# Attention units: the row maximum ahead of the projections' evictions, and 13 slots for value tiles instead of 11

## The chip, the cores and the metric

One Trainium2 chip, eight NeuronCores. All eight run the same program on their own share of the data, without talking to each other. The metric is the device time of the slowest core for one execution, in microseconds. Each core has a matrix engine (TensorE, PE in the profile), a vector engine (VectorE, DVE), an activation engine (ScalarE, ACT), GpSimd (POOL) and a queue of its own for transfers (SyncE, SP). They run their instruction streams in order and wait for each other through semaphores. TensorE writes to PSUM, eight banks of 512 float32 per partition.

## The reference, cut to what matters

The model has four layers; layers 0 and 2 are gated convolutions, layers 1 and 3 are attention. The change lies in the attention layers. Per sequence:

```python
q, k, v, z = na_project(h, na_w_in[j])          # one matrix product, four parts
s_loc = einsum('bjqhd,brjkhd->bhjqrk', q*scale, k_blk) + bias     # 8 x 32 neighbours, masked
s_ctx = einsum('bjqhd,blhd->bhjql', q*scale, k_ctx)               # 512 cached context keys
p = softmax(concatenate([s_loc, s_ctx]))
o = einsum(p_loc, v_blk) + einsum(p_ctx, v_ctx)
out = (o * silu(z)) @ na_w_out[j]
x = x + gate * out
```

A grid of 32 rows by 64 columns is split in two halves with some rows of overlap, one to a core; each core also has two prompt sequences of 256 tokens whose queries see only the prompt's own keys.

## The kernel before, in words

Every core handles 1616 grid tokens at first (fewer in later layers) and 512 prompt tokens, with the model dimension in eight chunks of 128 partitions. A generator, `Rota.order()`, writes one list of steps; each of the five engine programs walks that list and issues only what is its own in each step. So the order of steps in the list is the order of instructions in every queue, and a step that comes earlier in the list comes earlier on each engine that takes part in it.

An attention layer (`na_layer`, L406) runs over eight chunks n of two heads each. A chunk has 23 units in layer 1 and 18 in layer 3: first two prompt units (kind P), then grid units (kind S) of 64 queries for two heads. A unit passes these steps:

- A: TensorE computes its scores into one of two pairs of PSUM banks (banks 0 and 1, or 2 and 3): L1082 (bias), L1083 (neighbours), L1084 (context); L1068 for prompt units. The pair must be free, which the exponential of the unit two earlier does.
- B: VectorE takes the negated row maximum, L1437 (prompt: L1434), into the small tile ST.
- C: ScalarE takes the exponential with the sum of each row, L1294 (prompt: L1290), into one of four bf16 buffers P, and with that frees the banks. It waits for the maximum and for the transpose of the unit four earlier, which read the same P.
- D: VectorE takes the reciprocal (L1443) and scales P (L1448).
- T: SP transposes P by a DMA into one of three sets of PT (L790).
- V: three units later TensorE multiplies with the values (L1098, L1104, L1111) into bank 4.
- E: VectorE multiplies the finished output with the gate (L1460, L1473).

Woven into the units of chunk n are the projections of chunk n+1, the list `fill`: K tiles (`kk`, L1023, cast by VectorE, L1419), V tiles (`v`, L1045, evicted by ScalarE, L1228 or, for a half tile, L1232), Q tiles (`q`, L1034, evicted by ScalarE, L1264), prompt K and V (L1056, evicted by ScalarE, L1273) and the gate's Z tiles (`s`, L1034; ScalarE takes tanh, L1278, then VectorE makes the product, L1424). They use banks 5, 6 and 7 in turn. One item follows the D of each unit until the list is empty, in even chunks after 13 or 14 of the units. In the last chunk the list holds, instead of these, the output projection (L1013) with its residual sums (VectorE, L1411) and the next norm.

Value tiles belong to a pair of chunks. ScalarE evicts them to VN, where each row block rb of four grid rows has two slots of 256 elements; `v_slot` says which. GpSimd then copies the windows that the units need from VN to VW with 16 DMAs for row blocks 0 to 2 (`vwin` part 0) and 16 for the rest (part 1), L883. VN lies behind the gate tile GN in the buffer GT. Row block 3 has slots 4 and 5, as row block 2 does, so its eviction waits until part 0 has landed; there are 11 slots in all.

GpSimd's queue also carries the weight loads of 1 MB (L804), each released by the last matmul that reads its buffer, and the loads of bias and context keys and values for the next chunk (L866 to L868).

Of the kernel before, what the change touches and what calls it, by code (L numbers as in the profile page):

```python
# [7 lines left out]
BF16 = mybir.dt.bfloat16  # L8
# [7 lines left out]
NCH = 8  # L16
GW = 64
XW = 1616
TP = 512
# [9 lines left out]
PG = 1296  # L29
KP = 28 * GW  # L30
UW = 274
GWD = 272
# [142 lines left out]
class Rota:  # L175
# [230 lines left out]
    def na_layer(self, i):  # L406
# [3 lines left out]
        nu = len(pair) * NCH  # L410
        units = []
# [17 lines left out]
        for k in range(2):  # L429
            units[k]["sb"] = self.sbank(k)  # L430
            yield dict(k="A", x=units[k], sb=units[k]["sb"])
        yield dict(k="B", x=units[0], sb=units[0]["sb"])
        yield dict(k="C", x=units[0], sb=units[0]["sb"])
        fill = []
        evac = []
# [1 line left out]
        for k in range(nu):  # L437
            x = units[k]
            if x["first"]:
                yield from [self.item(s) for s in fill]  # L440
                n = x["n"]
                if n + 1 < NCH:
                    fill = self.items(i, n + 1)
                    if i == 1 and n < 6:
                        fill.insert(len(fill) // 2, "ada")
                else:
                    fill = []
                    tail = self.out_na(i, units, len(pair))
                    ready = next(tail)
            if k + 2 < nu:  # L450
                if units[k + 2]["first"]:
                    while fill:
                        s = fill.pop(0)
                        yield self.ada_step() if s == "ada" else self.item(s)
                units[k + 2]["sb"] = self.sbank(k + 2)
                yield dict(k="A", x=units[k + 2], sb=units[k + 2]["sb"])
            if k % len(pair) == LAG + 1 and x["n"] + 1 < NCH:
                yield dict(k="ctx", i=i, n=x["n"] + 1, units=units, npair=len(pair))
            if k + 1 < nu:
                yield dict(k="B", x=units[k + 1], sb=units[k + 1]["sb"])  # L460
                yield dict(k="C", x=units[k + 1], sb=units[k + 1]["sb"])
            yield dict(k="D", x=x)
            for e in evac:
                yield e
                emitted = e["x"]["u"]
            evac = []
            left = len(pair) - 2 - (k % len(pair))
            take = len(fill) if left <= 0 else -(-len(fill) // left)
            for s in [fill.pop(0) for _ in range(take)]:
                yield self.ada_step() if s == "ada" else self.item(s)  # L470
            if x["n"] == NCH - 1:
                got = 0
                while got < 3 and ready is not None and ready["need"] <= emitted:
                    yield from ready["steps"]
                    got += ready["cost"]
                    ready = next(tail, None)
            while sets and (sets[0][-1]["u"] <= x["u"] - LAG or k == nu - 1):
                if k == nu - 1 and sets[0][-1]["u"] == x["u"]:
                    yield dict(k="T", x=x)
                vset = sets.pop(0)  # L480
                if vset[0]["slot"] == 0:
                    for e in evac:
                        yield e
                    evac = []
                    bank = self.bank(4)
                yield dict(k="V", xs=vset, bank=bank)
                if vset[-1]["glast"]:
                    evac.append(dict(k="E", x=vset[-1], bank=bank))
            if k < nu - 1:
                yield dict(k="T", x=x)  # L490
# [52 lines left out]
def build_program(known=None):  # L543
# [40 lines left out]
    with ExitStack() as st:  # L584
# [3 lines left out]
        def sb(name, shape, dt):  # L588
            return st.enter_context(nc.sbuf_tensor(name, list(shape), dt))

        HT = sb("HT", [128, NCH, HW], BF16)
        GTF = sb("GT", [128, NCH * 8 * GWD], BF16)
        GC = GTF[:].rearrange("p (n f t) -> p n f t", n=NCH, f=8)
        GN = GTF[:, 0:NCH * (PG + TP)].rearrange("p (n t) -> p n t", n=NCH)
        VN = GTF[:, NCH * (PG + TP):NCH * (PG + TP) + 11 * 256].rearrange("p (b f) -> p b f", f=256)
        WB = [sb("WB%d" % k, [128, NCH, 512], BF16) for k in range(NWB)]
        T = [sb("T%d" % k, [128, 512], F32) for k in range(NT)]
        SQF = sb("SQ", [128, NCH * 404], BF16)
# [93 lines left out]
            return [(q, min(128, GW * (V_ROWS[i] - 4 * rb - 2 * q))) for q in range(2) if 4 * rb + 2 * q < V_ROWS[i]]  # L692

        def v_slot(rb):
            return 2 * rb if rb < 3 else 2 * rb - 2

        def tile_cols(tiles, ti):
            return tiles[ti] if 0 <= ti < len(tiles) else (PB, TP)
# [423 lines left out]
        def act_program(scalar):  # L1122
            ac = Waiter(scalar, S)
# [4 lines left out]
            for s in steps:  # L1128
                k = s["k"]
# [22 lines left out]
                elif k == "mod" and s["e"] < 3:  # L1152
                    e, ti, c, t = s["e"], s["ti"], s["c"], s["t"]
# [9 lines left out]
                elif k == "glu":  # L1163
                    i, n, ti, t = s["i"], s["n"], s["ti"], s["t"]
# [6 lines left out]
                elif k == "conv" and s["g"] % 2 == 0:  # L1171
                    i, n, g, bank = s["i"], s["n"], s["g"], s["bank"]
# [8 lines left out]
                elif k == "lst":  # L1181
                    i, n = s["i"], s["n"]
# [5 lines left out]
                elif k == "z":  # L1188
                    i, ti, m, bank = s["i"], s["ti"], s["m"], s["bank"]
# [27 lines left out]
                elif k == "v":  # L1217
                    i, n, rb, bank = s["i"], s["n"], s["rb"], s["bank"]
                    d = n // 2
                    ac.wait_ge(("pvv", i, d, rb), ("outdone", i - 1))  # L1220
                    if rb >= 3:
                        ac.wait_ge(("vwin", i, d, 0))
                    elif d > 0:
                        ac.wait_ge(("vwin", i, d - 1, 0), ("vwin", i, d - 1, 1))
                    parts = v_tiles(i, rb)
                    at = v_slot(rb)
# [396 lines left out]
```

## Time and profile before

| | |
|---|---|
| median of 3 runs | 2302.84 us (2300.15 to 2303.81) |
| the profiled execution, its own time | 2315.59 us |
| its span from first to last instruction, slowest core | 2313.7 us |
| the other cores' spans | 2279.9 to 2298.7 us |
| TensorE busy | 1701.9 us, 74% |
| VectorE busy | 1121.7 us, 48% |
| ScalarE busy | 892.9 us, 39% |
| GpSimd busy | 547.7 us, 24% |
| granted TensorE clock, mean | 0.854 |
| chain by engine | PE 40%, DMA 14%, DVE 13%, ACT 11%, issue 11%, POOL 5% |

The profile shows one execution on the slowest core. Busy time is time in which an instruction of the engine runs. The idle time of an engine is put down to whoever released it last. The chain that ended last is followed back from the end of the program, at each step to what released it. Layer 1 has its score units between about 658 and 1255 us of the span, layer 3 between about 1746 and 2260 us. The last chunk of each begins near 1170 and 2154 us.

### The profile page before, as it was taken

What the parts mean: (1) busy time and instruction counts of PE and PEld (TensorE: products, weight loads), DVE (VectorE), ACT (ScalarE), POOL (GpSimd) and SP (SyncE); (2) the same over time, 40 slices, a digit from 0 to 9 for tenths busy, and PEclk for the clock granted to TensorE, in tenths of its full rate; (3) what the DMA queues carried; (4) which work ended last, traced back from release to release, by engine and by line L of the source; (5) the groups of instructions that cost most, each with busy time, mean ns of one, the idle gap of its engine ahead of it and who ended that gap; (6) DMA issues with size and microseconds to landing.
All of it is one profiled execution on the core that took longest, in us unless ns stands there. A gap on an engine that the chain in (4) does not pass through costs nothing.

```text
span 2313.7 us, 37797 instructions; the slowest of 8 cores (2279.9 to 2313.7 us)
## 1 busy us (share of the span) xinstructions
PE 1701.9 (74%) x12064; PEld 1097.2 (47%) x12064; DVE 1121.7 (48%) x2312; ACT 892.9 (39%) x1808; POOL 547.7 (24%) x625
## 2 busy tenths in 40 slices
PE   0563888888787777878776678888867777768755
PEld 0332555556544434445444445566644535444544
DVE  0232222256346656666776322316635666656753
ACT  0340222445344544545544321235434544535321
POOL 0103343323321203004000134442341303131000
PEclk9966888889798988989988698889878888979876
DMA  9304866324457787698765546652445676676543
GB/s 162 121 19 89 160 136 139 115 86 130 100 87 128 133 119 128 111 146 144 116 135 140 156 103 135 148 153 70 119 108 115 118 115 121 113 117 107 107 119 99
DMA packets 427727, 275.85 MB, mean 119 GB/s; under 512 B 329488, under 2 KB 407568, under 8 KB 419856
## 3 DMA queue, kind: packets, MB, share of 16 engines
q1 hardware_dynamic: 351168, 118.85, 27.1%
q0 software_dynamic: 26448, 95.22, 23.2%
q10 hardware_dynamic: 49920, 59.38, 7.7%
q8 instruction: 103, 1.69, 0.3%
q14 instruction: 88, 0.72, 0.1%
HBM read 207.79 MB, written 54.59 MB: 113 GB/s over the span
## 4 chain that ended last, share of the span: by engine, by line
PE 40%; DMA 14%; DVE 13%; ACT 11%; issue 11%; POOL 5%; another core or an unknown queue 3%; SPq 2%; ACTq 1%; DVEq 1%; POOLq 0%
PE PS L952 8%; DMA ARENA<-ARENA 8%; DVE ST L1437 5%; PE PS L1013 5%; PE PS L985 4%; PE PS L1023 3%; PE PS L1034 3%; POOL ARENA L883 3%; PE PS L932 3%; ACT SQ L1141 2%; DMA ud<-ARENA 2%; ACT ARENA L1294 2%; PE PS L1045 2%; DVE ARENA L1411 2%
## 5 line engine op out<-in xcount | busy, mean ns | idle before, releaser
L1294 ACT ACTIVATE ARENA<-PS,ST 128x896 bf16<-128x896 f32 (+1 forms) x296 | 290.9, 983 | 423.6 <-DVE ST L1437 342.4
L1437 DVE TENSOR_REDUCE ST<-PS 128x1 f32<-128x896 f32 (+1 forms) x296 | 313.0, 1057 | 49.0 <-PE PS L1084 46.1
L952 PE MATMUL PS<-HT,WB 128*128 128x400 bf16 (+3 forms) x1152 | 260.1, 389 | 17.1 <-ACT HT L1160 12.7
L1013 PE MATMUL PS<-GT,WB 128*128 128x256 bf16 (+3 forms) x1536 | 241.5, 319 | 12.9 <-DVE GT L1399 7.2
L1082 PE MATMUL PS<-ARENA,IDB 128*128 128x384 bf16 (+1 forms) x296 | 102.8, 347 | 190.9 <-ACT ARENA L1294 146.9
L1034 PE MATMUL PS<-HT,WB 128*128 128x512 bf16 (+1 forms) x896 | 203.1, 373 | 0.0
L1013 PEld LDWEIGHTS PS<-GT,WB 128*128 128x128 bf16 x1536 | 160.6, 107 | 84.5 <-issue 21.6
L883 POOL DMA_DIRECT2D ARENA<-GT x256 | 138.6, 550 | 237.1 <-ACT GT L1228 210.2
L952 PEld LDWEIGHTS PS<-HT,WB 128*128 128x128 bf16 x1152 | 122.5, 108 | 145.8 <-issue 68.6
L1448 DVE TENSOR_SCALAR ARENA<-ARENA,ST 128x896 bf16<-128x896 bf16 (+2 forms) x424 | 160.4, 397 | 36.2 <-DVE ST L1443 1.4
L932 PE MATMUL PS<-ONE,SQ 128*64 128x1 bf16 (+4 forms) x960 | 61.7, 198 | 150.0 <-ACT SQ L1141 150.0
L827 POOL TENSOR_TENSOR ARENA<-ARENA,MK 128x5120 bf16<-128x5120 f32 x16 | 142.1, 8881 | 99.7 <-PE PS L962 53.2
L812 POOL TENSOR_TENSOR RS<-NV,NEGH 64x4 f32<-64x4 f32 (+4 forms) x30 | 30.3, 1011 | 563.4 <-DVE NV L1327 563.4
L1411 DVE SCALAR_TENSOR_TENSOR ARENA<-PS,GATE,ARENA 128x256 f32<-128x256 f32 (+3 forms) x192 | 124.7, 654 | 61.4 <-PE PS L1013 57.1
L1082 PEld LDWEIGHTS PS<-ARENA,IDB 128*128 128x128 bf16 x296 | 30.1, 102 | 246.1 <-issue 240.2
L1169 ACT ACTIVATE T<-PS 128x432 f32<-128x432 f32 (+3 forms) x72 | 38.5, 535 | 270.8 <-PE PS L952 270.8
L1023 PE MATMUL PS<-HT,WB 128*128 128x400 bf16 (+2 forms) x640 | 136.4, 366 | 5.4 <-ACT GT L1228 5.4
L1160 ACT ACTIVATE HT<-T,MODS 128x256 bf16<-128x256 f32 (+4 forms) x192 | 95.6, 560 | 107.9 <-DVE T L1342 107.9
L932 PEld LDWEIGHTS PS<-ONE,SQ 128*64 128x64 bf16 (+4 forms) x960 | 60.0, 164 | 159.3 <-issue 159.3
L985 PE MATMUL PS<-HT,WB 128*128 128x400 bf16 (+2 forms) x768 | 132.6, 339 | 2.4 <-DVE ARENA L1411 1.7
L1034 PEld LDWEIGHTS PS<-HT,WB 128*128 128x128 bf16 x896 | 89.3, 100 | 94.5 <-issue 6.9
L1104 PE MATMUL PS<-ARENA 128*128 128x256 bf16 (+1 forms) x608 | 102.4, 297 | 42.2 <-DMA ARENA<-ARENA 27.7
(99 smaller groups left out, 2731.0 us busy)
## 6 DMA issues: line engine op xcount, KB each, us to landing
WB<-ada_w POOLq DMA_DIRECT2D x24, 1024.0 KB, 10.7
ARENA<-GT POOLq DMA_DIRECT2D x176, 48.0 KB, 3.4
WB<-cab POOLq DMA_DIRECT2D x8, 1024.0 KB, 9.8
WB<-nwa POOLq DMA_DIRECT2D x8, 1024.0 KB, 9.8
WB<-nwb POOLq DMA_DIRECT2D x8, 1024.0 KB, 10.1
ARENA<-tm POOLq DMA_DIRECT2D x16, 480.0 KB, 6.7
ARENA<-xs SPq DMA_DIRECT2D x4, 1616.0 KB, 36.3
ARENA<-xs ACTq DMA_DIRECT2D x4, 1600.0 KB, 11.3
```

The source lines that it names most:

```text
L827: pool.tensor_tensor(out=DGF.rearrange("p (v m) -> p v m", m=16), in0=DWV[n % 2].unsqueeze(2).to_broadcast([128, 320, 16]), in1=MK[:].unsq ...
L883: pool.dma_start(out=VW[d % 2][32 * r:32 * r + 32, y, rb0:rb0 + m, :], in_=VN[p0:p0 + 32, at:at + 2 * m - 1:2, :]).then_inc(*up16("vwin%d" ...
L932: mm = tensor.matmul(PS(bank[0])[0:ns, q:q + 1], lhsT=SQ[:, c, q * ns:(q + 1) * ns], rhs=ONE1[:, 0:1], start=(c == 0), stop=(c == NCH - 1))
L952: mm = tensor.matmul(PS(bank[0])[:, :nt], lhsT=WB[w % NWB][:, c, col0:col0 + 128], rhs=HT[:, c, t0:t0 + nt], start=(c == 0), stop=(c == NC ...
L985: mm = tensor.matmul(PS(bank[0])[:, :nt], lhsT=WB[w % NWB][:, c, (m % 4) * 128:(m % 4 + 1) * 128], rhs=HT[:, c, t0:t0 + nt], start=(c == 0 ...
L1013: mm = tensor.matmul(PS(bank[0])[:, :nt], lhsT=WB[w % NWB][:, n, (m % 4) * 128:(m % 4 + 1) * 128], rhs=rhs, start=(n == 0), stop=(n == NCH ...
L1023: mm = tensor.matmul(PS(bank[0])[:, :nt], lhsT=WB[w % NWB][:, c, (n % 2) * 128:(n % 2) * 128 + 128], rhs=HT[:, c, t0:t0 + nt], start=(c == ...
L1034: mm = tensor.matmul(PS(bank[0])[:, :nt], lhsT=WB[w % NWB][:, c, col0:col0 + 128], rhs=HT[:, c, t0:t0 + nt], start=(c == 0), stop=(c == NC ...
L1294: scalar.activation(out=P[u % 4][:, 0:x["nk"]], in_=ps[:, 0:x["nk"]], func=AF.Exp, bias=STT[u % 4][:, 0:1], scale=1.0, accum_out=STT[u % 4 ...
L1411: vector.scalar_tensor_tensor(out=x, in0=y, scalar=GATE[:, i, gi_of(ti), m:m + 1], in1=x, op0=ALU.mult, op1=ALU.add).then_inc(*up("xu", (" ...
L1437: vector.reduce_max(out=STT[u % 4][:, 0:1], in_=ps[:, 0:x["nk"]], axis=AX.X, negate=True).then_inc(*up("max", ("max", u)))
L1448: vector.tensor_scalar(out=p, in0=p, scalar1=STT[u % 4][:, 8 + q:9 + q], scalar2=None, op0=ALU.mult).then_inc(*up("pn", *([("pn", u)] if q ...
```

## The change

In `na_layer` the maximum B of unit k+2 is put directly behind D of unit k and the finished outputs E, before the fill items that follow unit k. Before, the maximum of unit k+1 stood at the start of iteration k, behind the fill items of iteration k-1. At the start of a layer B of the first two units is issued at once. In the last chunk, too, B now stands ahead of the output projection's steps. C, and so all of ScalarE's order, and the orders of TensorE, GpSimd and SP stay as they are.

The buffer GT grows by 384 elements (768 bytes) in each partition, VN gets 13 slots, and each row block has two slots of its own. The eviction of row block 3 and later no longer waits for part 0 of the same pair; every eviction waits for both parts of the pair before.

```diff
         for k in range(2):
             units[k]["sb"] = self.sbank(k)
             yield dict(k="A", x=units[k], sb=units[k]["sb"])
-        yield dict(k="B", x=units[0], sb=units[0]["sb"])
+        for k in range(2):
+            yield dict(k="B", x=units[k], sb=units[k]["sb"])
         yield dict(k="C", x=units[0], sb=units[0]["sb"])
...
             if k + 1 < nu:
-                yield dict(k="B", x=units[k + 1], sb=units[k + 1]["sb"])
                 yield dict(k="C", x=units[k + 1], sb=units[k + 1]["sb"])
             yield dict(k="D", x=x)
             for e in evac:
                 yield e
                 emitted = e["x"]["u"]
             evac = []
+            if k + 2 < nu:
+                yield dict(k="B", x=units[k + 2], sb=units[k + 2]["sb"])
...
-        GTF = sb("GT", [128, NCH * 8 * GWD], BF16)
-        GC = GTF[:].rearrange("p (n f t) -> p n f t", n=NCH, f=8)
+        GTF = sb("GT", [128, NCH * (PG + TP) + 13 * 256], BF16)
+        GC = GTF[:, 0:NCH * 8 * GWD].rearrange("p (n f t) -> p n f t", n=NCH, f=8)
         GN = GTF[:, 0:NCH * (PG + TP)].rearrange("p (n t) -> p n t", n=NCH)
-        VN = GTF[:, NCH * (PG + TP):NCH * (PG + TP) + 11 * 256].rearrange("p (b f) -> p b f", f=256)
+        VN = GTF[:, NCH * (PG + TP):NCH * (PG + TP) + 13 * 256].rearrange("p (b f) -> p b f", f=256)
...
         def v_slot(rb):
-            return 2 * rb if rb < 3 else 2 * rb - 2
+            return 2 * rb
...
                     ac.wait_ge(("pvv", i, d, rb), ("outdone", i - 1))
-                    if rb >= 3:
-                        ac.wait_ge(("vwin", i, d, 0))
-                    elif d > 0:
+                    if d > 0:
                         ac.wait_ge(("vwin", i, d - 1, 0), ("vwin", i, d - 1, 1))
```

## Rows read from the trace of the kernel before

**Rows 1.** The page's first part: busy time, share of the span, instructions.

```profile
PE 1701.9 (74%) x12064; PEld 1097.2 (47%) x12064; DVE 1121.7 (48%) x2312; ACT 892.9 (39%) x1808; POOL 547.7 (24%) x625
```

**Rows 2.** Windows: stretch, length, busy us of PE, PEld, DVE, ACT, POOL, clock, DMA.

```profile
660.00:1170.00 510.00, 383.27 (x2541) 226.91 (x2542) 334.47 (x699) 249.47 (x565) 85.99 (x154) 0.90 0.76 126
1745.00:2154.00 409.00, 303.67 (x1879) 180.25 (x1877) 263.88 (x547) 200.23 (x454) 82.61 (x149) 0.87 0.67 116
...
260.00:400.00 140.00, 121.01 (x929) 77.78 (x928) 37.31 (x60) 31.55 (x53) 57.73 (x22) 0.84 0.68 142
```

**Rows 3.** Chain that ended last, shares by line, 660:1170, then 1745:2154.

```profile
by line: DMA ARENA<-ARENA 21.8%; issue 13.4%; DVE ST L1437 11.1%; PE PS L1023 5.6%; PE PS L1045 4.8%; ACT ARENA L1294 4.6%; POOL ARENA L883 4.6%; PE PS L1034 3.4%; PE PS L1084 3.2%; PE PS L1082 2.9%; ACT ARENA L1290 2.7%; ACT T L1278 2.6%; 
...
by line: DMA ARENA<-ARENA 12.8%; issue 12.4%; DVE ST L1437 9.0%; PE PS L1023 8.2%; PE PS L1034 7.1%; POOL ARENA L883 5.9%; PE PS L1045 4.7%; ACT ARENA L1294 4.3%; PE PS L1084 3.6%; ACT ARENA L1290 3.4%; PE PS L1082 3.3%; PE PS L1104 2.9%; D
```

**Rows 4.** Waits, whole span: engine, line, releaser: total us, times, longest.

```profile
ACT ARENA L1294 <- DVE ST L1437: 342.4, 171, 8.9
...
ACT ARENA L1294 <- DMA ARENA<-ARENA: 76.3, 26, 11.4
...
ACT GT L1228 <- DMA ARENA<-GT: 64.7, 8, 10.8
```

**Rows 5.** Waits of PE, 660:1170, then 1745:2154.

```profile
PE PS L1082 <- ACT ARENA L1294: 84.8, 55, 8.9
...
PE PS L1082 <- ACT ARENA L1294: 49.1, 36, 6.3
```

**Rows 6.** Timeline, a run of gate products: start us, us, instruction [idle before].

```profile
701.82 0.33 PE L1082 MATMUL PS<-ARENA,IDB 128*128 128x384 bf16 x1
...
705.10 0.32 PE L1082 MATMUL PS<-ARENA,IDB 128*128 128x384 bf16 x1 [0.84 <-ACT ARENA L1294]
...
705.54 0.69 DVE L1424 SCALAR_TENSOR_TENSOR GT<-T,PS 128x512 bf16<-128x512 f32 x1 [1.21 <-ACT T L1278]
...
706.14 1.08 DVE L1437 TENSOR_REDUCE ST<-PS 128x1 f32<-128x896 f32 x1
...
708.62 0.32 PE L1082 MATMUL PS<-ARENA,IDB 128*128 128x384 bf16 x1 [1.12 <-ACT ARENA L1294]
...
708.86 0.44 DVE L1424 SCALAR_TENSOR_TENSOR GT<-T,PS 128x272 bf16<-128x272 f32 x1 [1.00 <-ACT T L1278]
...
709.16 1.89 PE L1034 MATMUL PS<-HT,WB 128*128 128x512 bf16 x8
...
710.85 0.87 DVE L1473 TENSOR_TENSOR GT<-PS,GT 64x256 bf16<-64x256 f32 x2
...
711.69 0.32 PE L1082 MATMUL PS<-ARENA,IDB 128*128 128x384 bf16 x1 [0.65 <-ACT ARENA L1294]
...
715.22 0.32 PE L1082 MATMUL PS<-ARENA,IDB 128*128 128x384 bf16 x1 [2.05 <-ACT ARENA L1294]
```

**Rows 7.** Timeline at the value evictions: three rows of layer 1, one of layer 3.

```profile
744.63 8.71 POOL L883 DMA_DIRECT2D ARENA<-GT  x16 [32.51 <-ACT GT L1228]
...
756.38 1.09 ACT L1228 ACTIVATE GT<-PS 128x512 bf16<-128x512 f32 x2 [6.50 <-DMA ARENA<-GT]
...
758.49 0.32 PE L1082 MATMUL PS<-ARENA,IDB 128*128 128x384 bf16 x1 [3.62 <-ACT ARENA L1294]
...
1827.59 0.48 PE L1082 MATMUL PS<-ARENA,IDB 128*128 128x384 bf16 x1 [5.44 <-ACT ARENA L1294]
```

**Rows 8.** Waits of PE ahead of the units, 600:660, then 1690:1748.

```profile
PE PS L1045 <- ACT GT L1228: 4.2, 1, 4.2
...
PE PS L1023 <- ACT GT L1228: 5.4, 1, 5.4
```

**Rows 9.** Waits of ACT in the last chunks, 1170:1255, then 2154:2260.

```profile
ACT ARENA L1294 <- DVE ST L1437: 27.7, 16, 8.1
...
ACT ARENA L1294 <- DVE ST L1437: 57.2, 15, 7.9
```

**Rows 10.** Windows, a stall in layer 1; the DMA share is the last but one.

```profile
686.00:697.00 11.00, 6.32 (x38) 3.35 (x37) 5.38 (x11) 5.11 (x13) 0.00 (x1) 0.88 1.08 167
```

## What I expect of the change, worked out before it ran

> **What bounds the kernel now.** I read the page's busy shares first. TensorE is busy 74% of the span, VectorE 48%, ScalarE 39% [rows 1], so no engine is full and the time lies in hand-overs. The change touches only the two attention layers, so next I cut the trace into their main stretches, the chunks in which the next chunk's projections are woven between the score units: 660 to 1170 us and 1745 to 2154 us. TensorE is busy 383 of 510 us and 304 of 409 us there, at granted clocks 0.90 and 0.87, and the DMA engines 76% and 67% [rows 2]. Then I read the chain of work that ended last in both. Its largest groups are not matmuls: transposes of the probabilities (DMA ARENA<-ARENA) 21.8% and 12.8%, the maximum L1437 11.1% and 9.0%, and the window copies' issue L883 4.6% and 5.9% [rows 3]. The waits say who stood still: over the whole span ScalarE's exponential waited 342.4 us for the maximum, 76.3 us for transposes, and its value evictions L1228 waited 64.7 us, eight times, for window copies [rows 4]. A wait of ScalarE costs time only as far as TensorE stops for it, so the fifth view is TensorE's: its next scores waited for the exponential 84.8 us and 49.1 us in the main stretches [rows 5]. That idle time, not the 342.4 us, is what the first edit can work on; some of it is the value evictions' and the transposes' fault.
>
> **Part 1, the maximum goes ahead.** Nothing is removed: 328 maxima stay, about 1.08 us each for a 128x896 one [rows 6]. On VectorE the order per unit k was: reciprocal and scaling of k, finished outputs, fill evictions of k, maximum of k+2. Now the last two change places. The maximum needs the scores of k+2, which TensorE issues before the fill's matmuls. Everything that it is moved past is VectorE work: the K casts L1419, the gate products L1424, the modulation sums, and in the last chunk the residual sums and the norm's operations. It issues no DMA and passes no step of SP or GpSimd; ScalarE's order is untouched.
>
> Where the fill is a Q, V or prompt eviction (ScalarE's), VectorE had nothing between and nothing changes. Two kinds matter.
>
> Gate products. In the timeline of a run of four (704 to 716 us) VectorE sat idle 1.00 us until ScalarE's tanh came, made the product, and only then came the maximum (1.08) [rows 6]. TensorE's next scores in that run came after idle times of 0.84, 1.12, 0.65 and 2.05, together 4.66 us [rows 6]. With the maximum ahead, the wait for tanh is covered by it. What is late next is VectorE itself. From the product at 705.54 to the next at 708.86 is 3.32 us, of which 1.00 idle, so 2.32 busy; over the run's four slots, one with a narrow product (0.44, a quarter of a microsecond less) and one pair of output products (0.87), that is 3x2.32 + 2.07 + 0.87 = 9.9 us. The four slots took 13.4 (from 701.82, where the scores before began, to 715.22). So VectorE would allow 3.5 us a run, TensorE 4.66. I take 3.0, since a unit's scores, maximum and exponential still follow each other. The first layer has seven runs of four, the second seven of three: 7x3.0 + 7x2.25 = 37 us. Bounds: 0, if the transposes dictate, and 4.66 for every four, 7x4.66 + 7x3.5 = 57.
>
> K casts (56). Here the cast follows its matmuls directly and TensorE found the exponential ready: I saw hardly any TensorE idle behind them. I take 5 us, between 0 and 56x0.65 = 36 (the smallest of the four idle times above, as if each slot had it).
>
> Last chunks. ScalarE waited 27.7 and 57.2 us for maxima that stand behind the output projection's residual sums [rows 9]. But these slots hold 24 matmuls each, and scaling k+1 still stands behind the same sums. Of 84.9 us I take 8; 0 and 84.9 are the ends, and it lies near the lower one because three groups of eight matmuls already fill most of such a slot on TensorE.
>
> The added wait: VectorE now holds at the head of its queue for the scores of k+2, and behind it are the fill evictions of k. They need matmuls that TensorE issues after those scores, so the wait itself costs them nothing; only the maximum's 1.08 us can delay an eviction, and a projection's eight matmuls take 1.89 [rows 6]. Three PSUM banks in rotation cover the rest. If that cover were gone, a gate product would be late by at most 1.08 us, 49x1.08 = 53 us.
>
> **Part 2, 13 slots.** Value rows 12 to 15 (rb 3) used to be written over those of rb 2, so ScalarE waited until the 16 window copies of part 0 had been issued and had landed. In one case GpSimd issued them from 744.63 on for 8.7 us, ScalarE stood 6.50 us until 756.38, and TensorE's scores at 758.49 came after 3.62 us idle [rows 7]. In the other layer that idle is 5.44 us [rows 7]. Three such chunks in each: 3x3.62 + 3x5.44 = 27 us. Ahead of the first units of a layer, where the projections run alone, TensorE waited 4.2 and 5.4 us for the same evictions [rows 8]. Together 37 us on TensorE, against 64.7 us of ScalarE's [rows 4], which is the upper bound. The waits that remain are for the pair before, whose copies landed a chunk earlier. No DMA is removed, and GpSimd's order stays; part 1's 16 copies can now be issued right behind the context loads. The larger buffer costs 768 bytes a partition and no time.
>
> **What is given back.** The transposes do not get cheaper. Between 686 and 697 us one stall is a DMA matter alone, share 1.08 [rows 10], and the chain has 112 us (0.218x510) and 52 us (0.128x409) of this kind [rows 3]. A weight load is released by a projection's last matmul, so it comes earlier as well, and its transfer is as long as before. The probabilities have four buffers, so each slot shortened by a few tenths shortens the margin before ScalarE waits by about 1 us. ScalarE waited 26 times [rows 4]; with about 16 long enough to matter, that is 16 us. Where the V copies ran, copies, context and weight now come closer together: another 6 us. Sum: 22 us given back. Bounds: 0 and all 87.
>
> The DMA share says why I take so much. The Trainium skill, page "DMA: Bandwidth & Descriptors", section "Issuing engines are not separate DMA queues", says that transfers begun by any engine run on the same 16 DMA engines and interleave. By that rule the transposes on SP's queue have no path of their own past GpSimd's weight loads, and the trace's 1.08 agrees; it speaks against the change's full gain, and by it the 22 us would be nearer to the upper bound.
>
> **The sum.** 37 + 5 + 8 + 37 - 22 = 65 us. The profiled execution took 2315.6 us (span 2313.7), 12.8 more than the median of the runs shown, 2302.84. Against its own time that is 2250.6; as none of the terms hangs on what makes it longer, the median run goes to 2302.8 - 65 = 2238 us.
>
> **Rivals.**
> 1. Transposes take most of it (0.17). For it: they are the largest group of the chain and the share is near one around the loads. Against: between the loads there is slack, 76% and 67% on average. Then 60 of 87 us go: gain 27, 2276 us.
> 2. More than forecast (0.15): VectorE keeps its 3.5 us a run (+6), nothing is given back (+22), the last chunks bring 20 instead of 8 (+12). Gain 105, 2198 us. The clock belongs here too. The attention stretch with 75% of TensorE busy was granted 0.90, while a convolution stretch (260 to 400 us) with 121 of 140 us busy was granted 0.84 [rows 2], so by the rows a denser TensorE is no reason for a higher level between 1.2 and 2.4 GHz. The Trainium skill, "TensorE: Matmul & The Clock Gate", section "Part 1: The HAM clock gate", says the opposite direction: activity releases the throttle. By it fewer gaps would lift 0.89 by some 0.03, 687x0.03/0.89 = 23 us more gain; the rows disagree, and I leave it out of the sum.
> 3. The wait isn't what binds (0.07): TensorE's idle time comes from another releaser with the same date, the bank or the transpose, and the gain is under 5 us, 2300 us.
> 4. Slower (0.04): the denser stretch is granted less clock. TensorE is busy 687 us in the two stretches at about 0.89; a fall by 0.01 costs 7.7 us, so the 65 us are gone at 0.80, and at 0.79 the kernel takes 2302.8 + 12 = 2315 us. The convolution's 0.84 with 86% busy speaks for a fall of half this size at most.
>
> **How the numbers follow.** Forecast 2238 with 0.57, rivals 0.17, 0.15, 0.07, 0.04. The range goes from 2195, just below rival 2, to 2288, above rival 1, and leaves out rivals 3 and 4 and the tail under 2195. About 0.2% (4.6 us) is what a measurement of this kernel can tell from no change. Faster 0.57 + 0.17 + 0.15 = 0.89, same 0.07, slower 0.04.
>
> **What would show it.** ScalarE's wait for L1437 falls from 342 to under 200 us; in runs of gate products the maximum starts before the product and the slot takes 2.5 to 2.9 us instead of 3.3; L1437's share of the chain falls and that of the transposes or matmuls rises; no L1228 waits for ARENA<-GT and TensorE's 3.6 to 5.4 us gaps are gone; ScalarE's wait for transposes rises above 76 us; last chunks change little. I am wrong if TensorE's wait for L1294 falls by much more or less than the 60 us that the terms need, if the last chunks move by tens of us, or if the granted clock of the stretches leaves 0.86 to 0.91.

## Result: 1.6% slower, and the profile after

Over five runs each, interleaved on one chip, the changed kernel took 2346.4 us and the kernel before 2302.8 us: a ratio of 1.016 (95% interval 1.012 to 1.020). In two of the changed kernel's five runs one die ran longer at a lower granted clock, and the ratio leaves them out, as all ratios below do with such runs; the other three took 2341.1 to 2346.4 us. The forecast was 2238, its range 2195 to 2288. In the changed kernel some line numbers are two higher: scores L1084 to L1086, values L1106 and L1113, casts L1025, copies L885, loads L806, transposes L792; L1294, L1424 and L1437 keep theirs. The diffs below show only the deciding lines of each edit. The page of the profiled execution (2341.1 us, core 7):

```profile
span 2339.2 us, 37795 instructions; the slowest of 8 cores (2288.3 to 2339.2 us)
...
PE 1700.3 (73%) x12064; PEld 1100.8 (47%) x12064; DVE 1126.3 (48%) x2312; ACT 895.5 (38%) x1808; POOL 548.0 (23%) x625
...
q1 hardware_dynamic: 351168, 118.85, 30.8%
q0 software_dynamic: 26448, 95.22, 25.0%
```

The engines do the work of [rows 1] in the same busy times. The queues' packets, the same in number, held the 16 DMA engines longer: 30.8% and 25.0% of a longer span, where it was 27.1% and 23.2%. The waits over the whole span (engine, line, releaser: total us, times, longest):

```profile
ACT ARENA L1294 <- DMA ARENA<-ARENA: 228.0, 43, 16.5
ACT ARENA L1294 <- DVE ST L1437: 149.2, 109, 7.6
PE PS L1106 <- DMA ARENA<-ARENA: 101.9, 24, 15.7
```

The last of these in the kernel before:

```profile
PE PS L1104 <- DMA ARENA<-ARENA: 27.7, 9, 10.0
```

TensorE's own wait for a transpose has grown from 27.7 to 101.9 us. Beside [rows 4]: the wait for the maximum fell from 342.4 to 149.2 us, as meant. The wait for a transpose tripled, from 76.3 to 228.0, and with 43 occasions instead of 26 the mean one went from 2.9 to 5.3 us. No value eviction waits for window copies any more. The chain that ended last in 709:1185, as shares and then start, us and piece, of which the five longest stand:

```profile
by line: DMA ARENA<-ARENA 38.3%; PE PS L1036 9.6%; issue 7.2%; PE PS L1047 6.0%; PE PS L1025 5.8%; PE PS L1086 3.4%; PE PS L1106 3.4%; PE PS L1084 3.0%; ACT ARENA L1290 2.5%; DVE ST L1437 2.5%; PE PS L1113 2.4%; PE PS L1085 2.3%; PE PS L105
...
744.54 27.25 DMA ARENA<-ARENA
...
899.06 25.29 DMA ARENA<-ARENA
...
993.72 22.34 DMA ARENA<-ARENA
...
1061.75 28.03 DMA ARENA<-ARENA
...
1156.42 15.45 DMA ARENA<-ARENA
```

The transposes' share rose from 21.8% to 38.3% [rows 3]; in the second attention layer (1768:2181) it rose from 12.8% to 25.5%, with pieces of 20.73, 27.67 and 22.68 us. L1437 went from 11.1% to 2.5%. What was a wait on VectorE has become a few very long waits on DMA. TensorE's wait of its scores for the exponential fell only from 133.9 us in the two main stretches [rows 5] to 104.8, and much of that is now in the long waits. The timeline at the first of them:

```profile
722.59 8.80 POOL L885 DMA_DIRECT2D ARENA<-GT  x16 [32.94 <-ACT GT L1228]
...
731.39 0.59 POOL L868 DMA_DIRECT2D ARENA<-tm  x1
...
735.48 8.66 POOL L885 DMA_DIRECT2D ARENA<-GT  x16 [2.35 <-ACT GT L1232]
...
744.13 0.59 POOL L806 DMA_DIRECT2D WB<-ada_w  x1
...
744.54 30.64 SPq L792 DMA_TRANSPOSE ARENA<-ARENA  x4
...
755.68 1.01 ACT L1294 ACTIVATE ARENA<-PS,ST 128x896 bf16<-128x896 f32 x1 [7.77 <-DMA ARENA<-ARENA]
...
771.22 1.01 ACT L1294 ACTIVATE ARENA<-PS,ST 128x896 bf16<-128x896 f32 x1 [12.97 <-DMA ARENA<-ARENA]
```

GpSimd issues 16 window copies, the context loads, 16 more copies and a 1 MB load within 22 us. In the kernel before this took 26 us, with a pause between the two sets of copies (the first is at 744.63 [rows 7]):

```profile
762.13 8.66 POOL L883 DMA_DIRECT2D ARENA<-GT  x16 [7.13 <-ACT GT L1232]
770.79 0.59 POOL L804 DMA_DIRECT2D WB<-ada_w  x1
```

Where a transpose usually lands some 3 us after its issue, those that SP issued at 733.09, 737.70, 741.22 and 744.54 landed 9.4, 17.9, 29.9 and 27.25 us later. The first of them had landed before the weight load was issued, so the slowing begins with the copies, and the load joins it. ScalarE stands 7.77 and 12.97 us. The windows around it and around a stall of layer 3 (columns as in [rows 2]: the last three are clock, DMA share and GB/s):

```profile
722.00:732.00 10.00, 10.00 (x81) 7.43 (x79) 6.94 (x15) 3.89 (x8) 9.41 (x18) 1.00 0.75 143
732.00:744.00 12.00, 8.09 (x83) 5.28 (x82) 8.32 (x19) 5.26 (x10) 9.65 (x18) 0.99 1.22 137
744.00:750.00 6.00, 5.44 (x21) 2.36 (x20) 4.56 (x8) 1.10 (x2) 0.72 (x2) 0.74 1.35 153
750.00:770.00 20.00, 6.16 (x24) 2.65 (x21) 1.73 (x4) 2.50 (x6) 0.00 (x0) 0.69 1.29 67
...
1913.00:1921.00 8.00, 6.79 (x45) 3.70 (x43) 6.45 (x14) 4.98 (x9) 1.60 (x3) 1.00 0.93 174
1921.00:1947.00 26.00, 3.42 (x16) 1.76 (x16) 4.92 (x9) 1.10 (x2) 0.00 (x0) 0.57 1.28 66
```

These rows are the finding. In both stalls the DMA engines' share is 1.29 and 1.28, and they move 67 and 66 GB/s, where it was 153 and 174 just before. The share adds up the time of all packets and can pass 1; it doesn't say how much was moved. TensorE is busy 6.16 of 20 us and 3.42 of 26 us there, at a granted clock of 0.69 and 0.57. In layer 3 the trigger is another one, two weight loads 5.3 us apart:

```profile
1913.70 0.54 POOL L806 DMA_DIRECT2D WB<-nwa  x1
...
1919.02 0.53 POOL L806 DMA_DIRECT2D WB<-nwb  x1 [4.79 <-PE PS L1036]
...
1932.59 1.01 ACT L1294 ACTIVATE ARENA<-PS,ST 128x896 bf16<-128x896 f32 x1 [11.62 <-DMA ARENA<-ARENA]
...
1948.03 1.01 ACT L1294 ACTIVATE ARENA<-PS,ST 128x896 bf16<-128x896 f32 x1 [14.34 <-DMA ARENA<-ARENA]
```

The landings say the same (issues from 1745 us on: KB, median us from issue to landing):

```profile
WB<-nwa POOLq DMA_DIRECT2D x2, 1024.0 KB, 9.4
WB<-nwb POOLq DMA_DIRECT2D x2, 1024.0 KB, 25.3
```

In the kernel before, the two were issued 6.5 us apart, and the second, though it started while the first was still under way, took:

```profile
WB<-nwb POOLq DMA_DIRECT2D x2, 1024.0 KB, 10.8
```

The windows of that kernel just before the second load and just after:

```profile
1890.00:1898.60 8.60, 7.60 (x47) 3.95 (x45) 5.17 (x10) 4.04 (x8) 1.69 (x3) 1.00 0.77 147
1898.60:1910.00 11.40, 2.23 (x12) 0.64 (x9) 4.83 (x8) 2.07 (x5) 0.53 (x1) 0.68 1.15 132
```

A share of 1.15 with 132 GB/s: full, but moving. Still, TensorE is busy only 2.23 of 11.4 us here, and two transposes took 16.3 and 13.6 us, so the kernel before has a milder form of the same stall. On all eight cores, over the three pairs of loads in layer 3, the distance is 6.5 us in the kernel before and the second load lands in 8.0 to 15.4 us; after, it is 5.3 or 5.4 us and the landing 17.6 to 34.5. That the projections between the loads became 1.2 us quicker is all that I see changed at this place. Counted over all cores, a transpose took more than 20 us 11 times a core in the changed kernel and never in the kernel before.

**By chunk.** From the traces' timelines I took each chunk's length, from its first prompt score matmul to that of the next, as a mean over the eight cores, so that no single core decides. In us, chunks 0 to 6 of layer 1, then of layer 3, then the two sums:

| kernel | layer 1 | layer 3 | sums |
|---|---|---|---|
| before | 69.0 76.0 70.7 74.8 68.8 73.6 66.2 | 52.9 60.9 54.4 60.7 54.9 62.5 50.6 | 499, 397 |
| after | 65.1 78.4 70.4 86.8 68.1 82.0 67.4 | 63.7 55.1 66.8 56.0 65.9 55.6 47.8 | 518, 411 |

A collision is from here on such a meeting of transfers with a long stall. Chunks without one are shorter by up to 7 us (layer 3, chunks 1, 3, 5). Chunks 1, 3, 5 of layer 1 and 0, 2, 4 of layer 3 are longer by 2 to 12 us. The last chunks change by -2 and 0 us. In the profiled executions the eight cores end on average 21.3 us later (2313.9 after 2292.6), the slowest 25.5 us later; this execution of the kernel before was 12.8 us above its median.

### The profile page after: what moved, and what is told of

Its sections match the earlier page's. It is cut to its first block, busy times and chain, and to the rows that moved or that the text cites. A ratio compares the mean times of both kernels' runs of the same rounds, so it can differ in the third digit from the quotient of the medians.

```text
span 2339.2 us, 37795 instructions; the slowest of 8 cores (2288.3 to 2339.2 us)
## 1 busy us (share of the span) xinstructions
PE 1700.3 (73%) x12064; PEld 1100.8 (47%) x12064; DVE 1126.3 (48%) x2312; ACT 895.5 (38%) x1808; POOL 548.0 (23%) x625
## 3 DMA queue, kind: packets, MB, share of 16 engines
q1 hardware_dynamic: 351168, 118.85, 30.8%
## 4 chain that ended last, share of the span: by engine, by line
PE 46%; DMA 18%; DVE 10%; issue 9%; ACT 8%; POOL 3%; another core or an unknown queue 3%; SPq 2%; ACTq 1%; DVEq 0%; POOLq 0%
DMA ARENA<-ARENA 14%; PE PS L954 9%; PE PS L1036 5%; PE PS L1015 5%; PE PS L987 4%; PE PS L1047 3%; PE PS L1025 3%; PE PS L934 3%; ACT SQ L1143 2%; PE PS L1086 2%; DMA ud<-ARENA 2%; PE PS L964 2%; PE PS L976 2%; DVE ARENA L1411 2%
## 5 line engine op out<-in xcount | busy, mean ns | idle before, releaser
L1294 ACT ACTIVATE ARENA<-PS,ST 128x896 bf16<-128x896 f32 (+1 forms) x296 | 290.6, 982 | 399.8 <-DMA ARENA<-ARENA 228.0
L1437 DVE TENSOR_REDUCE ST<-PS 128x1 f32<-128x896 f32 (+1 forms) x296 | 313.6, 1059 | 63.3 <-PE PS L1086 59.3
L954 PE MATMUL PS<-HT,WB 128*128 128x400 bf16 (+3 forms) x1152 | 264.9, 394 | 15.5 <-ACT HT L1162 10.6
L1015 PE MATMUL PS<-GT,WB 128*128 128x256 bf16 (+3 forms) x1536 | 242.8, 320 | 12.8 <-DVE GT L1399 7.2
L1084 PE MATMUL PS<-ARENA,IDB 128*128 128x384 bf16 (+1 forms) x296 | 102.9, 348 | 167.9 <-ACT ARENA L1294 117.2
L1036 PE MATMUL PS<-HT,WB 128*128 128x512 bf16 (+1 forms) x896 | 208.3, 380 | 1.1 <-ACT SQ L1273 1.1
L885 POOL DMA_DIRECT2D ARENA<-GT x256 | 138.8, 559 | 250.9 <-ACT GT L1228 243.3
L1106 PE MATMUL PS<-ARENA 128*128 128x256 bf16 (+1 forms) x608 | 102.7, 298 | 117.2 <-DMA ARENA<-ARENA 101.9
L1443 DVE RECIPROCAL ST<-ST 128x1 f32<-128x1 f32 (+1 forms) x328 | 52.5, 160 | 196.6 <-ACT ARENA L1294 185.5
L987 PE MATMUL PS<-HT,WB 128*128 128x400 bf16 (+2 forms) x768 | 134.0, 341 | 2.4 <-DVE ARENA L1411 1.7
L1106 PEld LDWEIGHTS PS<-ARENA 128*128 128x128 bf16 x608 | 61.1, 106 | 154.2 <-issue 132.6
```

The lines of the kernel that those rows point to most:

```text
L885: pool.dma_start(out=VW[d % 2][32 * r:32 * r + 32, y, rb0:rb0 + m, :], in_=VN[p0:p0 + 32, at:at + 2 * m - 1:2, :]).then_inc(*up16("vwin%d" ...
L954: mm = tensor.matmul(PS(bank[0])[:, :nt], lhsT=WB[w % NWB][:, c, col0:col0 + 128], rhs=HT[:, c, t0:t0 + nt], start=(c == 0), stop=(c == NC ...
L987: mm = tensor.matmul(PS(bank[0])[:, :nt], lhsT=WB[w % NWB][:, c, (m % 4) * 128:(m % 4 + 1) * 128], rhs=HT[:, c, t0:t0 + nt], start=(c == 0 ...
L1015: mm = tensor.matmul(PS(bank[0])[:, :nt], lhsT=WB[w % NWB][:, n, (m % 4) * 128:(m % 4 + 1) * 128], rhs=rhs, start=(n == 0), stop=(n == NCH ...
L1036: mm = tensor.matmul(PS(bank[0])[:, :nt], lhsT=WB[w % NWB][:, c, col0:col0 + 128], rhs=HT[:, c, t0:t0 + nt], start=(c == 0), stop=(c == NC ...
L1106: tensor.matmul(ps[:, lo:lo + 128 * len(xs)], lhsT=VC[n % 2][:, c, :], rhs=PT[:, v, 0:len(xs), c, :], start=(c == 0), stop=False)
```

## Experiments

Theory A (collision): part 1 and part 2 save what was forecast, but several GpSimd transfers in flight beside SP's transposes cut the DMA rate, and that costs more. Rivals: B, a denser program is granted less clock, or the memory that all cores share is short; P, the new order on VectorE itself costs the time; Q, the transposes themselves are the bound, with no collision. Theories C to E are told with their runs. Each ratio is to the kernel before on the same chip in the same session, so ratios and not times are compared across sessions. The ratios of e5 and e11 rest on two runs each, the others on three to nine.

**Each half alone.**

```diff
e1: only the order of the maxima
+            if k + 2 < nu:
+                yield dict(k="B", x=units[k + 2], sb=units[k + 2]["sb"])
e2: only the slots
+            return 2 * rb
+                    if d > 0:
```

> Only part 1 (the maximum ahead of the fill's evictions); value tiles keep 11 slots and the wait of row block 3. Theory A (collision: the shorter slots are gained in full, but transposes and GpSimd's loads now overlap more, and while both are in flight the DMA rate falls to a third): the odd chunks of layer 1 keep the pause between the two parts of the window copies, so their new stalls of 9 and 15 us are mostly absent, while the even chunks of layer 3 keep theirs (two stalls of 13 to 15 us): 2270 to 2310 us. Theory B (a denser program is granted less clock, or memory is shared by eight cores; the loss goes with the density): 2320 us or more, spread over all chunks.

> Only part 2 (13 slots, row block 3 does not wait); the maximum stays where it was. Theory A: TensorE's gaps of 3.6 to 5.4 us at the value evictions go, but window copies, context loads and a weight load follow each other without a pause, and the odd chunks of layer 1 get most of the new stalls: 2295 to 2330 us. Theory B: a gain of some 25 us that stands, 2278 us.

Ratios 1.011 (1.003 to 1.018), on the 2303 us scale 2328 where A said 2310 at most, and 1.000 (0.996 to 1.004). The first time would fit B, but its loss is not spread over all chunks. The halves fail in different layers. With the maxima alone layer 1 falls from 499 to 489 us and layer 3 rises from 397 to 424, in its chunks 0, 2, 4 (66.7, 68.0, 66.6). With the slots alone layer 1 rises to 514, in chunks 3 and 5 (90.8, 80.7), and layer 3 falls to 390. So there are two collisions: two loads in layer 3, which the quicker units bring together (5.3 or 5.4 us apart in e1, where the second lands in 15.1 to 42.4 us over all cores; mostly 6.5 in e2, where it lands in 8.2 to 12.6 us but for one of 19.2, and one of 24.2 us in a pair 7.0 us apart), and copies with a load in layer 1, which part 2 brings together. The landing in e1's layer 3:

```profile
WB<-nwb POOLq DMA_DIRECT2D x2, 1024.0 KB, 32.2
```

**Loads shortened to a sixteenth**, on both kernels:

```diff
+                    cols = 256 if rota.short[idx] else 4096
```

> The kernel before, with every weight load that is issued in the attention layers (for their own projections and the modulation) cut from 4096 to 256 columns; these layers then compute with stale weights. It is the base for the next run. Theory A: it loses its stalls on transposes, some 100 us of the chain's 165 us: 2200 to 2250 us. Theory B: under 30 us of gain, 2275 us or more.

> The changed kernel with the same small weight loads. Theory A: without large loads to collide with, the change is worth what its slots say: 60 to 90 us faster than the kernel before with small loads. Theory B: within 15 us of it, or slower.

0.987 (0.980 to 0.994) and 0.969 (0.964 to 0.974). With most loads short the change is a gain of 1.8% (0.969/0.987), some 41 us where 60 to 90 were expected, and the kernel before gained less from it than A said. P falls here. In e4 the layers sum to 467 and 374 us. The edit left some loads of 1 MB, and two long chunks are where they stand: chunk 5 of layer 1 with 78.6 us, and chunk 4 of layer 3 with 69.6, where the landing is once more:

```profile
WB<-nwout POOLq DMA_DIRECT2D x2, 1024.0 KB, 26.8
```

**Loads in eight pieces**, one behind each of the next eight transposes:

```diff
+                put.setdefault(later[p], []).append(dict(k="wload", idx=w, part=p, of=PIECES))
```

> The changed kernel, with each weight load that falls into an attention layer's units cut into eight of 128 KB, one behind each of the next eight units. Nothing is left out and as many bytes are moved. Theory A (a long load in flight among queued transposes makes both slow): no piece is long enough, the stalls go as with small loads: 2225 to 2265 us. Theory B (bytes or shared memory are what is short): no gain, 2320 us or more.

> The kernel before with the same eight pieces. Theory A: it had few stalls to lose, as with small loads (33 us): 2270 to 2290 us, so that the change is worth 20 to 50 us on this base. Theory B: unchanged, 2303 us.

0.984 (0.979 to 0.989) on the changed kernel, 1.011 (1.007 to 1.015) on the kernel before, where I had expected a gain. Pieces cost the kernel before about 1% by themselves. Why is not shown: there are seven more issues a load, and ScalarE's wait for transposes rose from 76.3 to 103.6 us. Net of that the change is worth 2.7% on this base.

**SP holds its transposes until a load has landed:**

```diff
+                elif k == "wload" and held:
+                    sp.wait_ge(("w", s["idx"]))
```

> The changed kernel, but SP issues no transpose while a weight load of the attention layers is in flight: it waits for its landing. Theory A: the load then takes under 10 us instead of up to 27, but each hold costs some units: 2270 to 2330 us, with no stretch of high DMA share and low rate. Theory C (loads are slow because all eight cores load at the same time, whatever the transposes do): the loads still take 15 us and more, and each holds its transposes, 2350 us or more.

1.004 (1.001 to 1.007), better than 1.016 but no cure. Layer 3 falls to 384 us and layer 1 rises to 538: SP stood still for weight loads 20 times, 295 us in all. The loads of the two layers landed in 7.9 to 11.2 us by their medians, although all eight cores load as before, so theory C and B's shared memory do not explain the long landings. I then made the order on GpSimd's side, whose queue is busy 23% of the time.

**GpSimd holds a load until the last one has landed:**

```diff
+                    if inna:
+                        po.wait_ge(("w", prev))
+                    prev = idx
```

> The changed kernel, but a weight load in the attention layers waits until the one before has landed. If it takes two loads in flight at once to slow the transposes (layer 3's two stalls of 13 to 15 us), this brings 20 us or more back, 2320 us or less; if one load among queued transposes is enough (theory A), it changes little, 2330 to 2350 us.

> The kernel before with weight loads one at a time, the base for the others. Its loads rarely overlap (6 us apart in layer 3, and 2 to 4 us lost in each even chunk there): 2290 to 2303 us, so that the gain of the others is the change's and not the serial loads' own. Rival: serial loads help any version alike, 2265 us or less.

> Part 1 alone (11 slots) with weight loads one at a time. Chunks 1, 3 and 5 of layer 1 took 72 to 74 us with part 1 alone, and layer 3's even chunks 51 to 52 us with loads one at a time. If the two causes are separate, both hold: 2240 to 2265 us. If the loads' order moves the collision elsewhere: 2280 us or more.

On the changed kernel 0.987 (0.980 to 0.994), on the one before 0.998 (0.994 to 1.001), with the maxima alone 0.973 (0.969 to 0.976). In e8 layer 3 is cured, 366 us instead of 411; layer 1 is not, 513. The landing in e8's layer 3:

```profile
WB<-nwb POOLq DMA_DIRECT2D x2, 1024.0 KB, 9.3
```

In e11, where copies and load of layer 1 stand apart as before, both are short, 477 and 375. So the maxima are worth 2.5% (0.973/0.998) once the loads don't meet. As a mean over all cores of the two profiled executions it is 44 us (2290.3 to 2246.0).

**The load also waits for what else is in flight** (line numbers in e10 are ten higher than in the changed kernel): in e9 for the last transpose listed before it, in e10 and e15 for the latest window copies and context loads, in e14 for those alone, without the wait for the load before.

```diff
e9
+                            po.wait_ge(("pt", turned))
e10, e15 (and e14, without the first line)
+                        po.wait_ge(("w", prev))
+                        po.wait_ge(*copied)
```

> The changed kernel with weight loads one at a time (as the run before it) and, besides, each one held back until the transposes queued so far have landed. Layer 1's chunks 1, 3 and 5 still lose 9 to 13 us each with loads one at a time. Theory D (a load that starts on top of a backlog of transposes slows both): these chunks fall from 82 to 87 us to under 76, 2215 to 2240 us in all. Theory E (what counts are the window copies and context loads that are still in flight on GpSimd's queue when the weight load starts, not the transposes): little change, 2255 us or more.

> The changed kernel with weight loads one at a time, each held back until the window copies and context loads issued ahead of it have landed; the transposes are not waited for. Theory E: chunks 1, 3 and 5 of layer 1 fall under 76 us, 2215 to 2240 us. Theory D: little change, 2255 us or more.

> The changed kernel where a weight load waits only for the window copies and context loads ahead of it; weight loads may overlap each other again. If the two collisions are separate: layer 1's chunks 1, 3 and 5 stay under 76 us, layer 3's chunks 0, 2 and 4 go back to 62 to 67 us, some 2265 to 2290 us on the scale where the kernel before takes 2303 (ratio 0.984 to 0.995). If the landing wait alone cures both: ratio 0.965 or less.

> The kernel before with both waits of e10_landed. It had little of the collision, so within 1% of the kernel before (ratio 0.99 to 1.00), and the change on this base is worth 65 to 95 us. Rival: the waits help it as much as the changed kernel, ratio 0.97 or less.

| kernel | ratio (95%) | layer 1, chunks 1, 3, 5 | layer 3, chunks 0, 2, 4 | sums |
|---|---|---|---|---|
| e9 | 0.965 (0.955 to 0.974) | 71.5 74.0 70.3 | 46.9 49.4 48.6 | 480, 365 |
| e10 | 0.959 (0.956 to 0.962) | 70.7 73.3 70.4 | 50.9 52.6 51.8 | 477, 366 |
| e14 | 0.995 (0.992 to 0.999) | 70.6 74.3 69.7 | 63.7 65.8 66.6 | 492, 408 |
| e15 | 0.997 (0.994 to 1.001) | 75.2 75.6 73.7 | 54.5 53.5 54.9 | 496, 400 |

Theories D and E each said that only one of e9 and e10 would help, and both did; the traces tell why. When the load behind the copies of chunks 1, 3 and 5 of layer 1 is issued, 12 to 15 of the 16 copies are in flight in the changed kernel, 0 to 8 in e9 and none in e10, on all cores, while 1 to 4 transposes are in flight in each of the three. The wait for a transpose gave the copies time. e14 separates the two collisions: waiting for the copies cures chunks 1, 3 and 5 of layer 1 and leaves layer 3 as it was, to a tenth in chunk 0. In layer 1's even chunks the loads still meet without the wait for each other: chunks 0, 4 and 6 take 70.1, 70.8 and 69.9 us, against 66.5, 67.2 and 62.8 in e10. e10 has both waits and is the fastest kernel here that leaves nothing out, 4.1% faster than the kernel before. e15 is the control: the same waits bring the kernel before nothing sure. On a base without collisions the change is therefore worth 0.959/0.997, 3.8%, or about 89 us, with some 10 us either way by the two intervals. That is the slowest core; the mean over all cores of the two profiled executions falls by 70 us, from 2295.2 to 2225.0. No transpose took more than 20 us in e10, on any core. e10's page and waits:

```profile
span 2236.1 us, 37854 instructions; the slowest of 8 cores (2209.1 to 2236.1 us)
...
PE 1702.7 (76%) x12064; PEld 1104.6 (49%) x12064; DVE 1127.4 (50%) x2312; ACT 895.2 (40%) x1808; POOL 549.1 (25%) x625
...
ACT ARENA L1304 <- DMA ARENA<-ARENA: 122.5, 44, 6.4
...
PE PS L1094 <- ACT ARENA L1304: 60.9, 57, 4.4
```

ScalarE still waits 44 times for a transpose, as often as in the changed kernel, but 6.4 us at the longest instead of 16.5. This is the give-back that the forecast had meant: 122.5 us after 76.3. TensorE's wait for the exponential is 60.9 us over the whole span, where it was 146.9 before and 117.2 after. Its main stretches:

```profile
700.00:1140.00 440.00, 351.91 (x2395) 214.70 (x2393) 314.30 (x654) 232.09 (x520) 84.61 (x150) 0.91 0.83 138
1690.00:2090.00 400.00, 322.99 (x2033) 194.99 (x2030) 278.19 (x578) 216.11 (x493) 100.62 (x180) 0.90 0.74 128
```

With a DMA share of 0.83 they move 138 GB/s, more than before at 0.76 (126) [rows 2].

**Transposes cut to one block of 128** (all but those of each layer's chunk 0), GpSimd's transfers as in the changed kernel:

```diff
+                    if x["n"] > 0 and x["kind"] == "S":
+                        nchunk = 1
```

> The changed kernel, where the transposes of the grid units of chunks 1 to 7 carry 128 columns instead of 768 or 896, so that these units multiply old probabilities with the values; number and order of all transfers stay. If the transposes' bytes take part in the slowing: weight loads that took up to 27 us land in about 10, no stalls of 13 to 15 us, under 2240 us. If GpSimd's overlapping loads slow each other by themselves: landings of 20 us and more stay, 2290 us or more.

0.955 (0.948 to 0.962). Beside such short transposes, loads and copies do not collide: the second load lands in 9.4 us, and chunks 2 and 4 of layer 3 take 51.1 and 49.9 us.

```profile
WB<-nwb POOLq DMA_DIRECT2D x1, 1024.0 KB, 9.4
```

Chunk 0, with its transposes whole, keeps 63.3. One execution thus holds both cases at the same distance of 5.3 to 5.4 us: over all cores the second load lands in 8.4 to 14.8 us in chunks 2 and 4, and in 15.6 to 38.3 us in chunk 0. Both partners are needed. Q falls with e10, which has all transposes whole and is nearly as fast.

What stays open: which part of the DMA engines slows when the two kinds meet, and why loads 6.5 us apart, which overlap as well, seldom tip over while loads 5.3 us apart do on every core. The distance is not the whole condition: in layer 1 of e14 a load issued 7.7 us behind another landed in 9.6 us on one core and in 32.2 on another. The runs show that both kinds must be in flight and that fewer GpSimd transfers at once cure it, not what they contend for.

## Why the prediction was wrong, step by step

- **The failed step: "What is given back", 22 us with bounds 0 and 87.** It took a load's transfer to be "as long as before" and priced only the margin of the four buffers. In the collisions a load took 25 us instead of 10.8, and the longest pieces of transposes in the chain 20 to 28 us. By the ratios of the changed kernel and e10 the collisions cost (1.016 - 0.959) x 2303 = 131 us on the slowest core, in different sessions; as a mean over all cores of the two profiled executions it is 89 us (2313.9 and 2225.0), still without the ordinary give-back. The kernel became slower, so more was given back than gained, and even the upper bound, "all 87", was too low. That bound assumed that transposes could at worst eat the gain; nothing limits a newly made queue to the gain that made it.
- **The warning was there and read as a shade.** I had [rows 10], a share of 1.08 with the stall, and wrote that copies, context and weight "come closer together: another 6 us". I priced the approach, not the meeting. The Trainium skill, "DMA: Bandwidth & Descriptors", section "Issuing engines are not separate DMA queues", says that transfers of all engines interleave on the same DMA engines; by that the 22 us were to be nearer 87. That direction was right. The traces add that the sum of the rates falls too, from 174 to 66 GB/s.
- **Gate products, 37 us, with K casts 5 and last chunks 8: their sum is borne out on a base without collisions.** e11 over e12 is 2.5%, 57 us against 50 (44 as a mean over all cores); no run separates the gate products from the casts. In a run of gate products after, the maximum starts before the product and does not stand in the chain (start us, us, instruction):

```profile
787.99 0.33 PE L1084 MATMUL PS<-ARENA,IDB 128*128 128x384 bf16 x1
...
789.17 1.09 DVE L1437 TENSOR_REDUCE ST<-PS 128x1 f32<-128x896 f32 x1
...
790.26 0.33 PE L1084 MATMUL PS<-ARENA,IDB 128*128 128x384 bf16 x1
...
791.27 0.69 DVE L1424 SCALAR_TENSOR_TENSOR GT<-T,PS 128x512 bf16<-128x512 f32 x1 [1.01 <-ACT T L1278]
...
793.30 0.33 PE L1084 MATMUL PS<-ARENA,IDB 128*128 128x384 bf16 x1
...
794.99 0.32 PE L1084 MATMUL PS<-ARENA,IDB 128*128 128x384 bf16 x1
```

- These slots are 2.3, 3.0 and 1.7 us, where they were 3.1 to 3.5 [rows 6], and TensorE's scores no longer wait in them. I had said 2.5 to 2.9. VectorE still stood 1.01 us for the tanh ahead of one product, so that wait is not always covered. The scores of the last chunks brought 2 us together, not 8.
- **13 slots, 37 us: the wait is gone, as said, but the term was sized too high in the chunks.** In layer 3, where part 2 made few collisions, e2 gains 7 us in the chunks (forecast 3x5.44 = 16). Ahead of the units, as a mean over all cores, it gains about 5 us before layer 1 and 9 us between the last scores of layer 1 and the first of layer 3 (forecast 4.2 and 5.4). Between e11 and e10, which also holds the load back from the copies, lie 1.4%, 32 us, or 21 us as a mean over all cores, none of it in layer 1's chunks (477 us in both). Its own worth is thus bracketed, not measured by itself.
- **The sum without collisions was about right, its parts less so:** e10 over e15 gives 89 us on the slowest core and 70 as a mean over all cores. Both have the ordinary give-back in them, so they stand beside the forecast's 65, not its 87.
- **Rival 1** named the transposes, with 60 us where their collisions cost 89 to 131, and had them take only from the gain; **rival 4**, the only one on the slower side, had the wrong one. The changed kernel's stretches were granted 0.86 and 0.86, where they had 0.90 and 0.87, but these are stretches in which TensorE was busy less, 72% and 71%, with the stalls at 0.57 to 0.69. e10, which does the same work in less time, has TensorE busy 80% and 81% of its stretches at 0.91 and 0.90: no less clock for denser work, on the same core 4. The Trainium skill, "TensorE: Matmul & The Clock Gate", section "Part 1: The HAM clock gate", has activity releasing the throttle, and here e10 agrees with it, for the attention stretches. Why the convolution had 0.84 at 86% busy [rows 2] no run here shows, so it was no ground for rival 4.
- What was missing was a rival for two transfers that used not to overlap and now do. Its place could have been read: 26 us from the first copy to the load in layer 1.

## What to carry to other kernels

Where a change speeds up the code between DMA issues, list the transfers of every queue that will then be in flight together, and price a meeting at the worst landing, not at the usual one; the loss is not bounded by the gain. Read the DMA share with the GB/s beside it: here 0.83 at 138 GB/s was work, 1.28 at 66 GB/s a jam. The cure here was two waits on a queue with slack, worth nothing sure on the kernel before and 131 us by the ratios on the changed one, so a change that loses may lack only its neighbour's order.

## What was not expected of the hardware

- Transposes on SP's queue beside two or more of GpSimd's 1 MB loads or window copies: 66 and 67 GB/s at a share of 1.28 and 1.29, a load 25.3 to 32.2 us instead of 9 to 11. With the loads apart, or the transposes cut short, landings are back at 9.3 and 9.4 us.
- The step is steep: with layer 3's loads 6.5 us apart the second landed in 8.0 to 15.4 us in the kernel before, with 5.3 or 5.4 us in 17.6 to 34.5 in the changed one. The overlap of the loads alone is not enough, and a small speed-up of the code between them was. It is no fixed limit, as e2 had 19.2 us at 6.5 apart.
- Splitting the attention layers' loads into eight pieces on GpSimd cost the kernel before 1.1%, with the same bytes.
